# A decoder layer on eight cores: second homes for four buffers of the recurrence, another split of the first loads, and a new order of turns

**Profiler page.** How to read it: one execution, slowest core, us unless ns; L and a number is a source line. 1 busy time by engine, 2 the same in 40 slices (tenths; PEclk the granted TensorE clock), 3 DMA queues, 4 the chain that set the end, 5 groups by cost and what they waited for, 6 DMA issues and landing times.

```text
span 1819.7 us, 41699 instructions; the slowest of 8 cores (1810.3 to 1819.7 us)
## 1 busy us (share of the span) xinstructions
PE 1740.2 (96%) x14653; PEld 1135.0 (62%) x14657; DVE 897.0 (49%) x2156; ACT 929.2 (51%) x1819; POOL 225.0 (12%) x429
## 2 busy tenths in 40 slices
PE   6999999889899999999989999999999998999998
PEld 3665666655567776677756666666666665556666
DVE  3221667976542162157876641152127689764115
ACT  3321657876543352267977731252136788773113
POOL 2010111101111111012100001010010210000100
PEclk9999999999899999999999999999999998999999
DMA  9997889947999999689975857386665996543751
GB/s 184 179 152 119 130 129 150 143 67 117 181 169 171 167 192 166 108 128 158 169 128 94 168 93 119 64 158 124 101 99 92 157 162 113 94 80 50 120 90 71
DMA packets 70938, 234.60 MB, mean 129 GB/s; under 512 B 8528, under 2 KB 14800, under 8 KB 69968
## 3 DMA queue, kind: packets, MB, share of 16 engines
q0 software_dynamic: 60688, 211.38, 72.5%
q1 hardware_dynamic: 10048, 20.54, 3.8%
HBM read 428.16 MB, written 13.38 MB: 243 GB/s over the span
## 4 chain that ended last, share of the span: by engine, by line
PE 85%; DVE 5%; issue 4%; DMA 3%; ACT 3%; POOL 0%; DVEq 0%; ACTq 0%; POOLq 0%
PE ps L454 53%; PE ps L532 16%; PE ps L636 4%; PE ps L593 3%; PE ps L480 2%; PE ps L497 1%; PE ps L580 1%; PE ps L463 1%; DMA ring<-wgu 1%; DMA ring<-taps 1%; DMA TX_b<-x_in 1%; PE ps L569 1%; PE ps L610 1%; PE ps L677 1%; PE ps L598 0%
## 5 line engine op out<-in xcount | busy, mean ns | idle before, releaser
L454 PE MATMUL ps<-yg_a,ring 128*128 128x384 bf16 x2976 | 516.8, 326 | 0.7 <-DMA ring<-wgu 0.7
L454 PE MATMUL ps<-yg_b,ring 128*128 128x384 bf16 (+1 forms) x2976 | 463.8, 309 | 0.4 <-ACT TX_a L927 0.4
L454 PEld LDWEIGHTS ps<-yg_a,ring 128*128 128x128 bf16 x2976 | 289.3, 98 | 187.9 <-issue 3.6
L454 PEld LDWEIGHTS ps<-yg_b,ring 128*128 128x128 bf16 x2976 | 290.4, 98 | 145.2 <-issue 3.7
L1168 DVE TENSOR_TENSOR big_b<-Cp_b,ps 128x384 bf16<-128x384 f32 (+1 forms) x132 | 66.1, 507 | 258.3 <-PE ps L454 165.9
L1168 DVE TENSOR_TENSOR big_a<-Cp_a,ps 128x384 bf16<-128x384 f32 x132 | 71.8, 551 | 225.3 <-PE ps L454 189.5
L532 PE MATMUL ps<-big_a,ring 128*128 128x384 bf16 x1056 | 179.2, 326 | 0.0
L890 ACT ACTIVATE Cp_a<-ps 128x384 f32<-128x384 f32 x132 | 63.7, 489 | 225.6 <-PE ps L454 202.7
L199 ACT ACT_TABLE_LOAD x135 | 173.2, 1283 | 3.4 <-PEq L254 1.1
L890 ACT ACTIVATE Cp_b<-ps 128x384 f32<-128x384 f32 (+1 forms) x132 | 58.9, 454 | 213.6 <-PE ps L454 188.7
L532 PEld LDWEIGHTS ps<-big_a,ring 128*128 128x128 bf16 x1056 | 103.0, 98 | 66.3
(11 more groups left out here) (296 smaller groups left out, 2395.7 us busy)
## 6 DMA issues: line engine op xcount, KB each, us to landing
ring<-wgu POOLq DMA_DIRECT2D x132, 512.0 KB, 11.5
ring<-wd POOLq DMA_DIRECT2D x66, 512.0 KB, 8.1
ring<-win POOLq DMA_DIRECT2D x48, 512.0 KB, 9.5
ring<-taps POOLq DMA_DIRECT2D x48, 512.0 KB, 13.0
ring<-wout POOLq DMA_DIRECT2D x24, 512.0 KB, 11.4
ring<-kTs POOLq DMA_DIRECT2D x16, 512.0 KB, 12.5
ring<-vs POOLq DMA_DIRECT2D x16, 512.0 KB, 11.9
ring<-taps POOLq DMA_DIRECT2D x24, 256.0 KB, 9.8
```

Source lines behind the costliest of these rows:

```text
L454: ins = pe.matmul(out, l, m, start=(k == 0), stop=(k == n - 1))
```

**Starting point.**

- time, median of 3 runs: 1821.07 us (lowest 1820.81 us)
- profiled execution, its own time: 1821.25 us
- span of the profiled core (the slowest): 1819.7 us; the 8 cores 1810.3 to 1819.7 us
- mean granted TensorE clock, cores: 0.982 to 0.987
- TensorE matmuls busy: 1740.2 us, 96% of the span
- TensorE weight loads busy: 1135.0 us, 62%
- ScalarE busy: 929.2 us, 51%
- VectorE busy: 897.0 us, 49%
- GpSimd busy: 225.0 us, 12%
- chain that ended last: TensorE 85%, VectorE 5%, issue 4%, DMA 3%, ScalarE 3%
- table loads of ScalarE: 135, 173.2 us

**Reference program.**

```python
def rg_lru(x, h0, w_a, b_a, w_x, b_x, lam):
    r = sigmoid(per_head(x, w_a) + b_a);  i = sigmoid(per_head(x, w_x) + b_x)
    log_a = -LRU_C * r * softplus(-lam)
    a = exp(log_a)
    u = sqrt(-expm1(2.0 * log_a)) * (i * x)
    # associative scan over positions: h[t] = a[t] * h[t-1] + u[t]
    h = a_cum * h0 + b_cum
    return h, h[:, -1]

def token_mixer(h, conv4_buf, lru_h0, conv31_buf, p):
    z_x, z_g, z_v, z_gate = split(h @ p['w_in'])
    xc, new_conv4 = causal_dwconv(z_x, conv4_buf, ...)          # width 4
    lru, new_h = rg_lru(xc, lru_h0, ...)
    y_lru = gelu(z_g) * lru
    glu = z_v * sigmoid(z_gate)
    c, new_conv31 = causal_dwconv(glu, conv31_buf, ...)         # width 31
    y_conf = silu(layernorm(c, ...))
    return concatenate([y_lru, y_conf]) @ p['w_out'], new_conv4, new_h, new_conv31

def decoder_layer(x, ...):
    x = x + 0.5 * rmsnorm(swiglu(rmsnorm(x), ff1))              # d_ff 2816
    x = x + rmsnorm(token_mixer(rmsnorm(x), ...))
    x = x + rmsnorm(memory_attention(rmsnorm(x), mem_k, mem_v, w_q, w_o))   # 4 heads, 256 memory tokens
    x = x + 0.5 * rmsnorm(swiglu(rmsnorm(x), ff2))
    return x, ...
```

**Patch.**

`hs` (with the tanh `tr`), `u`, `a` and `s` of the recurrence get two homes each, taken in turn by even and odd chunks. The second home is in columns 8 to 15 of the set's tile `big`, which the mixer fills only at the normalised output `conf`; where those columns of set b hold the sample attention's result (pass 1, with 256 tokens) both homes are in TX, in narrower slices. The waits on chunk c - 1 become waits on chunk c - 2, and `conf` of chunk 0 waits for `ylru` of chunk 6. SyncE loads quarters 0 and 1 of set a's first tokens behind `vecs`, then waits for set b's last quarter before it loads the other small inputs; GpSimd's queue loads quarters 2 and 3 of set a and all of set b. All four turn strings and the bank string are new.

```diff
 TURNS = {
     "tensor": turns(
-        "a8bab7a4b2a2b3ab4a2b6a3ba2bab3abama2b3ab2abma4m3a4m3ab3aba3mba3maba2bab4a2ba3ba2mb2a3baba2b4abamaba2bamb3ababa4ba2b3a3ba4ba4ba2b2a2b4a7b17"
+        "a8b8a4b8ababab3abab3a3b3a3bab2a3bmb3a3m2a3bm2bamambmba3mb2a2b2a5bmb2a2baba4b2a3maba4ba6mbabab3amb3a2ba4b2a2b5a3ba9ba5b7a6b9ab8a2ba2ba2b4ab"
...
     "sync": turns(
-        "m3b8abab2am5bmamb2mabababa2b5"),
+        "m3b9a2babambm2a2bam4bamb3ab5"),
 }
...
@@ -306,6 +306,13 @@
         def flat(ap):
             return ap.rearrange("p c n -> p (c n)")
 
+        def mix_temps(rows, spare):
+            m = Half()
+            m.tg, m.xc = rows[:, 0, :], rows[:, 6, :]
+            m.gl = [rows[:, 7, :], rows[:, 5, :]]
+            m.hs, m.u, m.a, m.s = [[spare[:, i, :], rows[:, 1 + i, :]] for i in range(4)]
+            return m
+
         def mkhalf(sid):
             g = Half()
             g.sid = sid
@@ -326,9 +333,11 @@
             g.Zx = [sb("Zx%d_%s" % (i, sid), [128, 3 + W], BF16) for i in range(2)]
             big32 = flat(g.big[:])[:, 16 * W:22 * W].bitcast(F32).rearrange("p (c n) -> p c n", c=3)
             g.c = [g.yg[:, 4 + d, :] for d in range(4)] + [big32[:, d, :] for d in range(3)] + [g.TX[:, 0, :]]
-            g.tg, g.hs, g.u, g.a, g.s, g.xc = [g.TX[:, i, :] for i in (0, 1, 2, 3, 4, 6)]
-            g.r32 = g.hs
-            g.gl = [g.TX[:, 7, :], g.TX[:, 5, :]]
+            spare = flat(g.big[:])[:, 8 * W:16 * W].bitcast(F32).rearrange("p (c n) -> p c n", c=4)
+            g.mix = [mix_temps(g.TX, spare) for si in range(PASSES)]
+            if sid == "b":
+                narrow = flat(g.TX[:]).rearrange("p (c n) -> p c n", c=12)
+                g.mix[S_OUT] = mix_temps(narrow, narrow[:, 8:12, :])
             g.PT = [g.TX[:, 1 + i, :].bitcast(BF16).rearrange("p (m n) -> p m n", m=2) for i in range(2)]
             g.rinv = [g.TX[:, 3 + i, :] for i in range(2)]
             g.cq = [g.sd[:].bitcast(BF16).rearrange("p (i n) -> p i n", i=2), g.Cp[0][:].bitcast(BF16).rearrange("p (i n) -> p i n", i=2)]
...
@@ -933,30 +942,30 @@
                 yield
                 tables(GELU, SILU)
                 act.wait_ge(*pe_mix("lr", si, sid, c))
-                if c:
-                    act.wait_ge(*dve_mix("ylru", si, sid, c - 1))
+                if c >= 2:
+                    act.wait_ge(*dve_mix("ylru", si, sid, c - 2))
                 if (si, sid, c) == (0, "a", 0):
                     act.wait_ge(*dve_const("hb"))
-                act.activation(out=g.r32[:, :n], in_=ps[bank_of["lr", si, sid, c]][:, :n], func=AF.Tanh, bias=hb[:, 0, c:c + 1], scale=0.5).then_inc(
+                act.activation(out=g.mix[si].hs[c % 2][:, :n], in_=ps[bank_of["lr", si, sid, c]][:, :n], func=AF.Tanh, bias=hb[:, 0, c:c + 1], scale=0.5).then_inc(
                     *act_mix.up("tr", si, sid, c))
                 yield
                 tables(GELU, SILU)
                 act.wait_ge(*pe_mix("li", si, sid, c))
-                act.activation(out=g.u[:, :n], in_=ps[bank_of["li", si, sid, c]][:, :n], func=AF.Tanh, bias=hb[:, 1, c:c + 1], scale=0.5).then_inc(
+                act.activation(out=g.mix[si].u[c % 2][:, :n], in_=ps[bank_of["li", si, sid, c]][:, :n], func=AF.Tanh, bias=hb[:, 1, c:c + 1], scale=0.5).then_inc(
                     *act_mix.up("ti", si, sid, c))
                 yield
                 tables(LOGEXP)
                 act.wait_ge(*act_mix("tr", si, sid, c))
-                act.activation(out=g.a[:, :n], in_=g.r32[:, :n], func=AF.Exp, bias=cAh[:, c:c + 1], scale=cAh[:, c:c + 1]).then_inc(
+                act.activation(out=g.mix[si].a[c % 2][:, :n], in_=g.mix[si].hs[c % 2][:, :n], func=AF.Exp, bias=cAh[:, c:c + 1], scale=cAh[:, c:c + 1]).then_inc(
                     *act_mix.up("a", si, sid, c))
                 yield
                 tables(LOGEXP)
                 act.wait_ge(*dve_mix("aa", si, sid, c))
-                act.activation(out=g.s[:, :n], in_=g.s[:, :n], func=AF.Ln, bias=oneb[:, :], scale=-1.0).then_inc(*act_mix.up("l1", si, sid, c))
+                act.activation(out=g.mix[si].s[c % 2][:, :n], in_=g.mix[si].s[c % 2][:, :n], func=AF.Ln, bias=oneb[:, :], scale=-1.0).then_inc(*act_mix.up("l1", si, sid, c))
                 yield
                 tables(LOGEXP)
                 act.wait_ge(*act_mix("l1", si, sid, c))
-                act.activation(out=g.s[:, :n], in_=g.s[:, :n], func=AF.Exp, scale=0.5).then_inc(*act_mix.up("s", si, sid, c))
+                act.activation(out=g.mix[si].s[c % 2][:, :n], in_=g.mix[si].s[c % 2][:, :n], func=AF.Exp, scale=0.5).then_inc(*act_mix.up("s", si, sid, c))
 
             def conv_square(si, g, c):
                 sid = g.sid
@@ -984,6 +993,8 @@
                 for d in range(8):
                     yield
                     tables(SILU)
+                    if d == 0 and (si, sid) != (S_OUT, "b"):
+                        act.wait_ge(*dve_mix("ylru", si, sid, 6))
                     act.wait_ge(*pe_mix("back", si, sid, d))
                     act.activation(out=tokens_of(g.big[:, 8 + d, :n]), in_=in_tokens(ps[bank_of["conf", si, sid, d]][:, :n]), func=AF.Silu,
                                    bias=V("conf_ln_b", d), scale=V("conf_ln_g", d)).then_inc(*act_mix.up("conf", si, sid, d))
...
@@ -1259,42 +1270,42 @@
                 yield
                 dve.wait_ge(*act_mix("ti", si, sid, c))
                 dve.wait_ge(*act_mix("xc", si, sid, c))
-                dve.scalar_tensor_tensor(out=g.u[:, :n], in0=g.u[:, :n], scalar=1.0, in1=g.xc[:, :n], op0=ALU.add, op1=ALU.mult).then_inc(
+                dve.scalar_tensor_tensor(out=g.mix[si].u[c % 2][:, :n], in0=g.mix[si].u[c % 2][:, :n], scalar=1.0, in1=g.mix[si].xc[:, :n], op0=ALU.add, op1=ALU.mult).then_inc(
                     *dve_mix.up("u1", si, sid, c))
                 yield
                 dve.wait_ge(*act_mix("a", si, sid, c))
-                if c:
-                    dve.wait_ge(*dve_mix("u2", si, sid, c - 1))
-                dve.tensor_tensor(out=g.s[:, :n], in0=g.a[:, :n], in1=g.a[:, :n], op=ALU.mult).then_inc(*dve_mix.up("aa", si, sid, c))
+                if c >= 2:
+                    dve.wait_ge(*dve_mix("u2", si, sid, c - 2))
+                dve.tensor_tensor(out=g.mix[si].s[c % 2][:, :n], in0=g.mix[si].a[c % 2][:, :n], in1=g.mix[si].a[c % 2][:, :n], op=ALU.mult).then_inc(*dve_mix.up("aa", si, sid, c))
                 yield
                 dve.wait_ge(*act_mix("s", si, sid, c))
                 dve.wait_ge(*dve_mix("u1", si, sid, c))
-                dve.scalar_tensor_tensor(out=g.u[:, :n], in0=g.u[:, :n], scalar=0.5, in1=g.s[:, :n], op0=ALU.mult, op1=ALU.mult).then_inc(
+                dve.scalar_tensor_tensor(out=g.mix[si].u[c % 2][:, :n], in0=g.mix[si].u[c % 2][:, :n], scalar=0.5, in1=g.mix[si].s[c % 2][:, :n], op0=ALU.mult, op1=ALU.mult).then_inc(
                     *dve_mix.up("u2", si, sid, c))
                 yield
                 dve.wait_ge(*dve_mix("u2", si, sid, c))
                 if n > pr:
                     if c == 0:
                         dve.wait_ge(*in_h0("h0"))
-                    av, uv, hv = r8(g.a[:, pr:n]), r8(g.u[:, pr:n]), r8(g.hs[:, pr:n])
+                    av, uv, hv = r8(g.mix[si].a[c % 2][:, pr:n]), r8(g.mix[si].u[c % 2][:, pr:n]), r8(g.mix[si].hs[c % 2][:, pr:n])
                     dve.tensor_tensor(out=tmp16[:, :], in0=av[:, :, 0], in1=h0[:, c, :], op=ALU.mult).then_inc(*dve_mix.up("ah", c))
                     dve.wait_ge(*dve_mix("ah", c))
                     dve.tensor_tensor(out=uv[:, :, 0], in0=uv[:, :, 0], in1=tmp16[:, :], op=ALU.add)
                     dve.memset(av[:, :, 0], 0.0).then_inc(*dve_mix.up("cut", c))
                     dve.wait_ge(*dve_mix("cut", c))
-                    dve.tensor_tensor_scan(out=g.hs[:, pr:n], data0=g.a[:, pr:n], data1=g.u[:, pr:n], initial=0.0, op0=ALU.mult,
+                    dve.tensor_tensor_scan(out=g.mix[si].hs[c % 2][:, pr:n], data0=g.mix[si].a[c % 2][:, pr:n], data1=g.mix[si].u[c % 2][:, pr:n], initial=0.0, op0=ALU.mult,
                                            op1=ALU.add).then_inc(*dve_mix.up("scans", c))
                     dve.wait_ge(*dve_mix("scans", c))
                     dve.tensor_copy(out=h0[:, c, :], in_=hv[:, :, 7])
                 if (si, sid) != (0, "a"):
                     dve.wait_ge(*dve_mix("hc", *half_before(g, si), c))
-                dve.tensor_tensor_scan(out=g.hs[:, :pr], data0=g.a[:, :pr], data1=g.u[:, :pr], initial=h_carry[:, c:c + 1], op0=ALU.mult,
+                dve.tensor_tensor_scan(out=g.mix[si].hs[c % 2][:, :pr], data0=g.mix[si].a[c % 2][:, :pr], data1=g.mix[si].u[c % 2][:, :pr], initial=h_carry[:, c:c + 1], op0=ALU.mult,
                                        op1=ALU.add).then_inc(*dve_mix.up("scan", si, sid, c))
                 yield
                 dve.wait_ge(*dve_mix("scan", si, sid, c))
-                dve.tensor_copy(out=h_carry[:, c:c + 1], in_=g.hs[:, pr - 1:pr]).then_inc(*dve_mix.up("hc", si, sid, c))
```

(73 more changed lines are left out.)

3 lines of the change are left out of this document (removed).

**After the run.** The edit hardly moved the run time (-0.43%).

| | before | after |
|---|---|---|
| time, median of 7 executions | 1820.81 us | 1811.93 us |
| time, median of the 5 undisturbed ones | 1819.67 us | 1810.67 us |
| ratio of the runs, 95% interval | | 0.9957 [0.9943, 0.9971] |
| span of the slowest core, profiled | 1819.7 us | 1808.2 us |
| mean span of the 8 cores | 1815.4 us | 1805.5 us |

The change took 5 to 10 us off, 9 us by the medians; the prediction was 1810.5 us. In some executions, called disturbed here, the cores of one or both dies show a lower granted clock and the time is some per cent longer; ratios use the undisturbed ones alone. The lines on idle time and on the half clock are sums over the traces: the time in which TensorE ran no product, and half of the time in which its granted clock was 0.5 of 2.4 GHz. They overlap in part, since the clock is also low in idle time.

The account below looks back on a forecast made before the run. The prediction took TensorE to bound the kernel nearly everywhere, with gains left where it idles late in each mixer. It summed 1.5 + 9 = 10.5 us off 1821 us to 1810.5 us, range 1797 to 1823 us.

Parts of the forecast that it names:

- the start: First loads of the kernel: all data shares the same transfer engines, so an earlier start of only about 1.5 us.
- the mixers' full windows: Four 20 us windows late in the mixers, ScalarE and VectorE nearly full in two: 9 us to come back there.
- the sum of b ahead of a's product: At the start, the tensor queue has set b's sum ahead of set a's first gate product; no separate size given.
- a pool of 31 us: Four mixer windows: 21.4 us of TensorE idle time plus 10 us lost to the low clock; about 30% taken as gain.
- the direct cost of the old wait: Gate tanh in the mixers, waiting for the previous chunk's product: 2.9 + 2.1 us of ScalarE idle, called small.
- the new wait ahead of the first normalised chunk: Late in the mixer: it comes long after the product it names and costs nothing.
- The rival of the prediction: Mixers: full engines push work back, two more windows at 1.2 GHz cost 7 us, giving 1828 us; no separate chance given.

**Why the prediction was right in its number and wrong in its place.**

**The time.** Forecast were 1810.5 us and came 1811.9 us, a ratio of 0.9957 [0.9943, 0.9971]. The direction and the size were right; the sum behind them was 1.5 us at the start and 9 us in the mixers' full windows. The traces show 0.8 us at the start and 9.0 us behind it, but only 0.6 us of these in the stretches that hold those windows, so that the total came out right is luck.

**The start.** The forecast took the transfers as the bound and 1.5 us as the gain. With only the first loads put back the idle time of TensorE in the first 60 us went from 14.2 to 16.4 us, and with only the new loads under the old order it was 13.4 us, against 15.2 us before. The loads are worth 1.8 to 2.2 us; the new order gives about 1 us of it back. The likely reason, not tested by itself, is that TensorE takes all eight of set b's sums before set a's first gate product, where it took one. The forecast had named the sum of b ahead of a's product as a cost, and didn't see that the new order would lengthen it.

**The mixers: the step that failed.** The forecast took its pool from four windows late in the mixers, where ScalarE and VectorE are almost full, added their idle time and clock loss up to a pool of 31 us, and said that 30% of it, 9 us, would come back as the recurrence overlaps. The pool was in the wrong place. Compared at the same progress through its products, TensorE lost 1.0 us between 314 and 421 us, lost 0.6 us in the mixers of pass 1 and gained 2.2 us in those of pass 2: these stretches hold all four windows and gave 0.6 us. Of the 9.8 us by which its last product ended earlier, 6.3 us came between 210 and 314 us, where TensorE waited for neither engine in either kernel. The main cause of the measured outcome is that in this stretch TensorE ran out of instructions, much less so after the change: they come as 16 KB blocks of 256, which landed up to 13 us after they were due, behind the weight slabs, and before the change short products had by then used up the 293 instructions that it had left. On all 8 cores of the kernel before the block requested at 269 us came 12.8 us later (median), and all had stopped after exactly 293 instructions, 11.1 us after the request; under the new order it came 12.1 us after its request, with 249 run. Idle time there fell from 4.4 to 2.2 us per core, and the loss to the half clock (half of the time at 1.2 GHz) from 4.0 to 0.2 us. In the kernel before, with nothing changed but half of the slab bytes left out in these mixers, the idle time without a releaser fell to 1.0 us, the loss to the clock to 0.2 us, and at 314 us the kernel stood 6.2 us ahead of the one with whole slabs; its time was 0.9975 [0.9961, 0.9989] of before.

The forecast had read the profile's waits by engine and passed over the ones marked "issue" (the profile shows nothing that was waited for), although one of 3.7 us, at 282 us, stood in that list and the window around it had a granted clock of 0.83.

**The second homes.** The forecast put the direct cost of the old wait at 5 us and called it small, and looked to the order for the rest. For the old order that is right: with second homes and new loads under the old order the kernel took 0.9989 [0.9971, 1.0008] of before, no difference that can be measured. That the new wait ahead of the first normalised chunk costs nothing was right too: ScalarE's idle time ahead of these chunks was put down to TensorE alone. But the homes are what lets the new order stand. With one home the new order would stand still in five places of VectorE's queue; with the recurrence moved forward there and one home it took 1870.3 us, with the same moves and both homes 1818.6 us, so a single home costs this order 52 us. ScalarE waited 53 us ahead of the gate tanh for the product of the chunk before, where it had waited 5 us in the kernel before, and TensorE waited for the tanh. A wait that costs 5 us in an order made around it says nothing of what it costs in an order made without it.

**The rival of the prediction,** that the full engines would only push their work back and another stretch would fall to 1.2 GHz (1828 us), is seen in part: in pass 1 the mixers gave 0.6 us back, with ScalarE at 19.83 of 20 us in one window and 2.1 us more lost to the clock there. It was smaller than the gains.

**What stays open.** Between 421 and 477 us the new order gained 2.5 us, and there too it was short of instructions less: gaps without anything waited for fell from 2.7 to 0.6 us per core between 450 and 500 us. No run lightened the traffic there, so this is read from the traces alone. The 1.0 us lost between 314 and 421 us and the 2.2 us gained in pass 2 are not traced to one cause. With half slabs in both orders the new order led by 7.0 us (mean of the cores), not by the 2 to 5 us that were expected if it only spared the late instructions in that one stretch; 1.7 us of this lead stood at 314 us and 2.0 us came between 421 and 477 us, and the rest is not explained. Whether an order made for one home could place the short products as well was not tried. Why blocks land earlier under the new order (5.7 us for 9.3 us at the block requested at 240 us, by the medians) was not tried by itself.

**What to carry to other kernels.**

Read the "issue" gaps of a bound engine before sharing out a gain among the others: a gap in the middle of a group without waits, with the granted clock falling behind it, is a cost that an order or lighter traffic can remove; second buffers alone, under the old order, left 3.6 of the 4.4 us. Lay the two traces over each other by progress before believing a sum that came out right. And price a buffer by undoing it inside the new order as well as by adding it to the old one: here the answers were 52 us and nothing that could be measured.
